# Modulation vectors at the entry of a diffusion layer, made directly in columns

## The chip, the core and the metric

The kernel runs on one core of a Trainium2 chip. The metric is device time in microseconds (us). The engines are named as in the profile: PE (TensorE matmuls), PEld (its weight loads), DVE (VectorE), ACT (ScalarE), POOL (GpSimd) and SP (SyncE, which issues most transfers).

## What is computed

One layer: a token-mixing sub-layer (retention and SSD heads) and a mixture of experts. Only its entry matters here:

```python
act_c, act_cc = silu(c), silu(c_ctx)                 # two vectors of 1024
mod  = act_c  @ w_mod + b_mod                        # sh1, sc1, g1, sh2, sc2, g2 = split(mod, 6)
modc = act_cc @ w_mod + b_mod
h  = rmsnorm(x,   norm_pre_mix) * (1 + sc1)  + sh1   # 2048 tokens
hc = rmsnorm(ctx, norm_pre_mix) * (1 + sc1c) + sh1c  # 256 context tokens
q, k, v, g, z, xbc, dtf, dtb = split(h @ w_in)       # hc likewise
```

The first projection can't begin before sh1 and sc1 (2 x 1024 numbers, for both vectors) are known: they are sums over the first 2048 columns of `w_mod`, 8 MB of float32.

## The kernel before

`front` projects nine pairs of 128-token tiles. The context pair is turn 0; in it only k, v and dt are made. Tokens are transposed by `turn_x` into `xT` (PSUM), and `modulate(t, j)` on ACT applies the modulation per feature, since a feature is a partition there: 8 activations of 128x128 whose scale and bias are columns of `cols`, then one 128x1024 copy into `hh` (the high part). `low_h` on DVE subtracts to get the low part `hl`. Weights are split in the same way: `high_first` on ACT and `low_first` on DVE turn twelve 512 KB slices (`FIRST`, in the order k, v, q, four each) from a ring of 4 buffers `w_first` into `w_high` and `w_low`. `load_first(n)` on SP waits for `low_first(n - 4)`.

How `cols` is made before. SP loads `c` and `c_ctx` as columns (4 bytes per element), four 2 MB slabs `wm[0..3]` of 512 columns each (shift, shift, scale, scale), then the norm weights and biases, again as columns of 4-byte elements. PE multiplies each slab by `c_both` (each vector repeated 64 times as stationary operand): 8 matmuls of 512 columns per slab. DVE copies each sum out (`leave_row`); 16 matmuls of 2 columns turn the rows into columns (L825, one bank); four small DVE operations (L952 to L956) add bias and norm weight. A float32 matmul is two instructions in the profile.

Orders written out by hand, which the prediction follows:

- ACT: silu, `square(0, 0..1)`, `high_first` 0 to 5, wait for `cols`, `modulate(0, 0)`, `high_first` 6 and 7, `modulate(0, 1)`, `high_first` 8 to 11, `high(0)`, then `square(1, 0)`.
- DVE: ... `low_first` 0 to 5, `cols`, `low_h(0, 0)`, `low_first` 6 and 7, `low_h(0, 1)`, `low_first` 8 to 11, `low(0)`, `norm(1, 0)`.
- SP: w_mod, x of turn 0, norm and bias columns, `load_first` 0 to 11, `load_w(0)`, `load_rope(0)`, `load_x(1)`.
- PE: slabs 0 and 1, `turn_x(0, 0)`, slabs 2 and 3, the 16 turning matmuls, `turn_x(0, 1)` (waits until `modulate(0, 0)` has read `xT`), k0, k1, `turn_x(1, 0)` (`TURN_X` puts it after k1), v0, v1, `turn_x(1, 1)`, dt, then turn 1.

Of the kernel before, what the change touches and what calls it, by code (L numbers as in the profile page):

```python
# [20 lines left out]
F32 = mybir.dt.float32  # L21
# [190 lines left out]
def front(nc, kit, io, g, dram):  # L212
# [5 lines left out]
    OUT = 2 * P + 2  # L218
    NS = NT * SH
    QUARTERS = 4  # L220
    NMOD = 4
# [38 lines left out]
    with ExitStack() as st:  # L260
        wh, wl = g["w_high"], g["w_low"]
        wdt = kit.sb("w_dt", [P, KD, 32], F32R, stack=st)
        hh_at = nc.sbuf_base
        hh = kit.sb("hT_high", [P, 2, KD, 2 * P], F32R, stack=st)
        hl_at = nc.sbuf_base
# [4 lines left out]
        ccol = kit.sb("ccol", [P, 2, KD], stack=st)  # L270
        ncol = kit.sb("ncol", [P, KD], stack=st)
        bcol = kit.sb("bcol", [P, 2, KD], stack=st)
        under = nc.sbuf_base
        tok = kit.sb("tok", [P, 2, 4 * 512], stack=st)
        rope_at = nc.sbuf_base
# [4 lines left out]
        hraw = place("hT_whole", [P, KD, P])  # L280
        dtr = place("dt_out", [32, 2 * P])

        wm = [kit.at(f"w_mod{t}", [P, KD, 512], at) for t, at in enumerate((g["w_high_at"], g["w_low_at"], hh_at, hl_at))]
        shift_scale = kit.at("shift_scale", [P, NMOD * 512], g["w_high_at"])
        w_first = kit.at("w_first", [P, RING, 2, 512], under)
        both = kit.at("c_both", [P, KD, P], rope_at)

        place = kit.places(g["w_high_at"])
        chb = place("ch", [P, NCH, EXT])
# [27 lines left out]
        wm_in = kit.landing("w_mod_in", NMOD)  # L317
# [4 lines left out]
        spread = kit.counter("c_spread", 2)  # L322
        row_acc = kit.counter("mod_row_acc")
        row = kit.counter("mod_row")
        turned_mod = kit.counter("mod_columns_turned")
        cols = kit.counter("mod_columns_ready", 4)
# [69 lines left out]
        def _(sp):  # L396
# [72 lines left out]
            for n, src in enumerate((io["c"].rearrange("a d -> (a d)"), io["c_ctx"])):  # L469
                sp.dma_start(ccol[:, n, :], src.rearrange("(k p) -> p k", p=P), allow_slow_non_contiguous=True).then_inc(c_in.sem(0), 16)  # L470
            msrc = io["w_mod"].rearrange("o (k p) (n f) -> n p (o k) f", p=P, f=512)
            sp.dma_start(wm[0][:], msrc[0]).then_inc(wm_in.sem(0), 16)
            sp.dma_start(g["ident"][:, :], io["ident"]).then_inc(ident_in.sem(0), 16)
            load_x(0)
            for t in range(1, NMOD):
                sp.dma_start(wm[t][:], msrc[t]).then_inc(wm_in.sem(t), 16)
            sp.dma_start(ncol[:, :], io["norm_pre_mix"].rearrange("o (k p) -> p (o k)", p=P), allow_slow_non_contiguous=True).then_inc(cols_in.sem(0), 16)
            sp.dma_start(bcol[:].rearrange("p a k -> p (a k)"), io["b_mod"][:, 0:2 * D].rearrange("o (k p) -> p (o k)", p=P), allow_slow_non_contiguous=True).then_inc(cols_in.sem(0), 16)
            for n in range(len(FIRST)):
                load_first(n)  # L480
            load_w(0)
            sp.wait_ge(row_acc.sem, row_acc.at(NMOD - 1))
            load_rope(0)
            load_x(1)
            load_w(1)
# [102 lines left out]

        @block.gpsimd
        def _(pool):  # L590
            nc.gpsimd.memset(g["neghalf"][:], -0.5).then_inc(consts.sem, 1)
# [12 lines left out]
            nc.gpsimd.memset(chb[:, :, EXT - 2:EXT], 0.0).then_inc(padded.sem, 1)  # L604

        @block.scalar
        def _(act):
# [53 lines left out]
            act.wait_ge(c_in.sem(0), c_in.at(0))  # L661
            nc.scalar.activation(g["csil"][:], ccol[:], ACT.Silu).then_inc(csilu.sem, 1)
# [8 lines left out]
            modulate(0, 1)  # L671
            for n in range(8, len(FIRST)):
                high_first(n)
            high(0)
# [86 lines left out]
        def _(pe):  # L761
# [13 lines left out]
            def free(p, t, o):  # L775

                before = [(p, t, q) for q in made(p, t) if q % NB == o % NB and q < o]
                if not before and t:
                    before = [(p, t - 1, q) for q in made(p, t - 1) if q % NB == o % NB]
                if not before and p:  # L780
                    before = [(0, LAST_TURN, q) for q in made(0, LAST_TURN) if q % NB == o % NB]
                if before:
                    left(pe, *before[-1])
                elif p == 0 and t == 0:
                    pe.wait_ge(cols.sem, cols.at(0))

            def products(p, s, o):
                c, j = OUTS[p][o]
# [21 lines left out]
                        m = nc.tensor.matmul(bank, h[:, s, k, span], (wh if high_ else wl)[:, PLACE[c], k], start=(k == 0 and n == 0), stop=(k == KD - 1 and n == 2))  # L810
                return m

            pe.wait_ge(spread.sem, spread.at(0))
            for t in range(NMOD):
                pe.wait_ge(wm_in.sem(t), wm_in.at(0))
                for k in range(KD):
                    m = nc.tensor.matmul(acc[:, t], both[:, k], wm[t][:, k], start=(k == 0), stop=(k == KD - 1))
                m.then_inc(row_acc.sem, 1)
                if t == 1:
                    pe.wait_ge(ident_in.sem(0), ident_in.at(0))  # L820
                    turn_x(0, 0)
            for t in range(NMOD):
                pe.wait_ge(row.sem, row.at(t))
                for b in range(4 * t, 4 * t + 4):
                    m = nc.tensor.matmul(acc[:, NMOD, 2 * b:2 * b + 2], shift_scale[:, b * P:(b + 1) * P], g["ident"][:, 0:65:64], start=True, stop=True)  # L825
            m.then_inc(turned_mod.sem, 1)
            turn_x(0, 1)
            for t in range(NGR):
                if t:
# [50 lines left out]
        def _(dve):  # L880
# [65 lines left out]
            leave_row(3)
            low_first(5)
            turned_cols = acc[:, NMOD, 0:32].rearrange("p (a k c) -> p a k c", a=2, c=2)
            dve.wait_ge(cols_in.sem(0), cols_in.at(0))
            dve.wait_ge(turned_mod.sem, turned_mod.at(0))  # L950
            for n in range(2):
                V.tensor_tensor(g["cols"][:, n], turned_cols[:, n], bcol[:, n, :, None].to_broadcast([P, KD, 2]), ALU.add).then_inc(cols.sem, 1)  # L952
            dve.wait_ge(cols.sem, 2)
            V.tensor_scalar(g["cols"][:, 1], g["cols"][:, 1], 1.0, None, ALU.add).then_inc(cols.sem, 1)
# [1632 lines left out]
```

## Time and profile before

| | |
|---|---|
| three runs, median | 2426.53 us (2424.98 to 2428.33) |
| the profiled execution | 2426.86 us, its span 2425.2 us |
| PE busy | 2209.7 us, 91% of the span |
| DVE, ACT, POOL busy | 1399.5, 1056.5, 645.2 us |
| first projection matmul of the context | starts at 51.67 us |
| first matmul of v | starts at 66.64 us |

The page gives the busy time of each engine, the costliest groups, and the chain that ended last. The change lies in the first 3% of the span, so a reader has to go to the timeline (instructions in order of time, merged where they follow each other), the waits, and the sums of short stretches with the granted clock of TensorE.

### The profile page before, as it was taken

The numbers are of one execution on the slowest core, as the hardware profiler recorded it, in microseconds if no ns is written. First come the engines' busy times: TensorE is split into PE (matmuls) and PEld (weight loads), VectorE is DVE, ScalarE is ACT, GpSimd is POOL, SyncE is SP. The second block draws the span as 40 slices with busy tenths as digits, with TensorE's granted clock in tenths as the row PEclk, the third lists the DMA queues.
The fourth block names the chain that finished last, engine by engine and source line by source line (L and its number), as shares of the span: only waits on it lengthen the run. The fifth ranks groups of instructions, "written<-read, shape, count | busy, mean of one in ns | idle before, by whom it ended". The sixth has DMA issues, their size and how long they took to land. (4 is left out here: it accounts for less than half of the span.)

```text
span 2425.2 us, 35328 instructions
## 1 busy us (share of the span) xinstructions
PE 2209.7 (91%) x11572; PEld 1835.8 (76%) x11573; DVE 1399.5 (58%) x2063; ACT 1056.5 (44%) x1517; POOL 645.2 (27%) x646
## 2 busy tenths in 40 slices
PE   7999999999997769997999839999999999999890
PEld 4788888899997658886888737777777777777770
DVE  3422222376555658886577745855666664647776
ACT  3332232243223136665222225745666664546763
POOL 0000000000000648886122232222333333223213
PEclk9999999999998979998999869999999999999995
DMA  8542333656553976664553245987988887758997
GB/s 280 191 157 97 125 122 155 180 160 199 167 176 98 368 272 220 224 221 171 182 192 139 105 143 149 350 277 217 309 257 257 277 250 229 230 165 256 349 349 293
DMA packets 302556, 518.78 MB, mean 214 GB/s; under 512 B 38486, under 2 KB 211062, under 8 KB 297704
## 3 DMA queue, kind: packets, MB, share of 16 engines
q1 hardware_dynamic: 276040, 439.52, 53.5%
q0 software_dynamic: 17216, 44.60, 8.4%
q10 hardware_dynamic: 9216, 33.56, 3.4%
q8 instruction: 51, 0.84, 0.2%
q14 instruction: 33, 0.27, 0.0%
HBM read 397.28 MB, written 129.09 MB: 217 GB/s over the span
## 5 line engine op out<-in xcount | busy, mean ns | idle before, releaser
L2385 DVE TENSOR_TENSOR e_w_low<-e_w_whole,e_w_high 128x2048 fp32r<-128x2048 f32 x192 | 431.2, 2288 | 92.3 <-ACT e_w_high L2337 91.2
L2337 ACT ACTIVATE e_w_high<-e_w_whole 128x2048 fp32r<-128x2048 f32 x192 | 356.4, 1907 | 24.6 <-PEq L1680 12.0
L2291 PE MATMUL e_pG<-e_w_high,e_xT 128*128 128x512 f32 x768 | 305.2, 397 | 1.2 <-ACT e_xT L2330 1.2
L2292 PE MATMUL e_pG<-e_w_low,e_xT 128*128 128x512 f32 x768 | 305.1, 397 | 0.0
L810 PE MATMUL proj_acc<-w_high,hT_high 128*128 128x512 f32 x672 | 264.3, 393 | 3.8 <-DVE hT_low L892 3.8
L810 PE MATMUL proj_acc<-w_low,hT_high 128*128 128x512 f32 x672 | 262.7, 391 | 0.0
L810 PE MATMUL proj_acc<-w_high,hT_low 128*128 128x512 f32 x672 | 262.6, 391 | 0.0
L2310 PE MATMUL e_pY<-e_w_high,e_hT 128*128 128x512 f32 x768 | 224.7, 404 | 0.0
L2295 PE MATMUL e_pG<-e_w_high,e_xT 128*128 128x512 f32 x768 | 195.6, 397 | 0.0
L1076 DVE SCALAR_TENSOR_TENSOR conv_out<-ch,cw,conv_out 128x258 f32<-128x258 f32 x288 | 120.4, 482 | 94.4 <-ACT conv_out L721 94.2
L2291 PEld LDWEIGHTS e_pG<-e_w_high,e_xT 128*128 128x128 f32 x768 | 145.2, 189 | 37.0 <-issue 1.6
L2310 PEld LDWEIGHTS e_pY<-e_w_high,e_hT 128*128 128x128 f32 x768 | 141.5, 189 | 41.1 <-issue 10.0
L2292 PEld LDWEIGHTS e_pG<-e_w_low,e_xT 128*128 128x128 f32 x768 | 145.2, 189 | 35.5
L2295 PEld LDWEIGHTS e_pG<-e_w_high,e_xT 128*128 128x128 f32 x768 | 144.6, 188 | 35.1
L800 PE MATMUL proj_acc<-hT_high,w_high 128*128 128x256 f32 x576 | 164.2, 285 | 0.0
L800 PE MATMUL proj_acc<-hT_high,w_low 128*128 128x256 f32 x576 | 163.7, 284 | 0.0
L800 PE MATMUL proj_acc<-hT_low,w_high 128*128 128x256 f32 x576 | 163.7, 284 | 0.0
L810 PEld LDWEIGHTS proj_acc<-w_high,hT_high 128*128 128x128 f32 x672 | 126.9, 189 | 30.1 <-DVE hT_low L892 4.5
L810 PEld LDWEIGHTS proj_acc<-w_high,hT_low 128*128 128x128 f32 x672 | 126.7, 188 | 26.6
L810 PEld LDWEIGHTS proj_acc<-w_low,hT_high 128*128 128x128 f32 x672 | 126.9, 189 | 25.4
L1888 PE MATMUL r_py<-r_w_high,r_yT 128*128 128x512 f32 x512 | 145.1, 400 | 0.0
L2394 DVE SCALAR_TENSOR_TENSOR e_hid<-e_sg,e_rows_held,e_pG 128x256 f32<-128x256 f32 x96 | 45.7, 476 | 163.6 <-ACT e_sg L2342 154.9
(290 smaller groups left out, 4160.8 us busy)
## 6 DMA issues: line engine op xcount, KB each, us to landing
e_w_whole<-in_moe_w_gate_dram SPq DMA_DIRECT2D x64, 1024.0 KB, 8.2
e_w_whole<-in_moe_w_up_dram SPq DMA_DIRECT2D x64, 1024.0 KB, 11.0
e_w_whole<-in_moe_w_down_dram SPq DMA_DIRECT2D x64, 1024.0 KB
by_token<-tok SPq DMA_DIRECT2D x32, 512.0 KB, 3.6
w_in_raw<-in_w_mod_dram SPq DMA_DIRECT2D x32, 512.0 KB, 3.7
m_tok<-by_token SPq DMA_DIRECT2D x16, 768.0 KB, 5.5
s_kv<-by_token SPq DMA_DIRECT2D x20, 512.0 KB, 5.7
modulated_high<-hT_high SPq DMA_DIRECT2D x9, 1024.0 KB, 3.9
```

The costliest lines, as they stand in the source:

```text
L800: m = nc.tensor.matmul(bank[:, b * 2 * P:(b + 1) * 2 * P], a[:, PLACE[c], k, w], h[:, s, k], start=(k == 0 and n == 0), stop=(k == KD - 1 ...
L810: m = nc.tensor.matmul(bank, h[:, s, k, span], (wh if high_ else wl)[:, PLACE[c], k], start=(k == 0 and n == 0), stop=(k == KD - 1 and n = ...
L1076: V.scalar_tensor_tensor(out=v[:, c], in0=chb[:, c, k:k + OUT], scalar=cw[:, k, c:c + 1], in1=v[:, c], op0=ALU.mult, op1=ALU.add).then_inc ...
L1888: m = nc.tensor.matmul(py[:, s, n], yT[:, s, part, k], with_[:, k, n * 512:(n + 1) * 512], start=(k == 0 and part == 0 and with_ is wh), s ...
L2291: nc.tensor.matmul(pG[:, half], xT[:, 0, k], wh[:, half, w], start=(k == 0), stop=False)
L2292: nc.tensor.matmul(pG[:, half], xT[:, 0, k], wl[:, half, w], start=False, stop=False)
L2295: m = nc.tensor.matmul(pG[:, half], xT[:, 1, k], wh[:, half, k * 512:(k + 1) * 512], start=False, stop=(k == KD - 1))
L2310: m = nc.tensor.matmul(pY[:, n], hT[:, part, k], with_[:, 2, c0:c0 + 512], start=(k == 0 and part == 0 and with_ is wh), stop=(k == DE // ...
L2337: nc.scalar.activation(wh[:, third, part], raw[:, third, part], ACT.Copy).then_inc(whs.sem, 1)
L2385: nc.vector.tensor_tensor(wl[:, third, part], raw[:, third, part], wh[:, third, part].bitcast(F32), ALU.subtract).then_inc(wls.sem, 1)
L2394: nc.vector.scalar_tensor_tensor(out=hid[:, half * 256:(half + 1) * 256], in0=sg[:, half], scalar=held[:, 1, 2:3].bitcast(F32), in1=pG[:, ...
```

## The change

- `c` and `c_ctx` are loaded as 8 rows of 128 each (512 bytes per row) and turned by one PE transpose; bias and norm weights as 24 rows, turned by another. No transfer of 4-byte elements is left.
- The slabs come in the order shift 0, scale 0, shift 1, scale 1 (`MODS`), each as two halves of 1 MB (4 of the 8 feature blocks k), with a semaphore per half.
- `mod_products`: the weights are the stationary operand and the two vectors the moving one, two columns wide; the result lands in columns. Per slab 4 blocks x 8 k = 32 products. The two halves of a slab have sums of their own, which DVE adds.
- For slab 1 PE makes only block 0; blocks 1 to 3 are summed by DVE (`scale_sums`: 16 operations of 128x384), and six matmuls against a column of ones add over the partitions.
- `cols` is made in two halves (features 0 to 511, then 512 to 1023), and the first context tile is modulated and split in two halves, `modulate_half` and `low_half`.
- `low_first` 4 and 5 now stand behind the second half of `cols`, and 6 and 7 behind `low_h(0, 1)`.

```diff
-            pe.wait_ge(spread.sem, spread.at(0))
-            for t in range(NMOD):
-                pe.wait_ge(wm_in.sem(t), wm_in.at(0))
-                for k in range(KD):
-                    m = nc.tensor.matmul(acc[:, t], both[:, k], wm[t][:, k], start=(k == 0), stop=(k == KD - 1))
-                m.then_inc(row_acc.sem, 1)
...
+            def mod_products(i, blocks):
+                for half in range(2):
+                    pe.wait_ge(wm_in.sem(2 * i + half), wm_in.at(0))
+                    for b in blocks:
+                        at = 16 * (i % 2) + 8 * half + 2 * b
+                        for k in range(4 * half, 4 * half + 4):
+                            m = nc.tensor.matmul(acc[:, SUMS + i // 2, at:at + 2], wm[i][:, k, b * P:(b + 1) * P], g["csil"][:, :, k], start=(k % 4 == 0), stop=(k % 4 == 3))
+                return m
...
+            turn_rows(0, 0, 2 * KD)
+            pe.wait_ge(csilu.sem, csilu.at(0))
+            mod_products(0, range(4))
+            pe.wait_ge(cols_in.sem(0), cols_in.at(0))
+            turn_rows(1, 32, 32 + 3 * KD)
+            mod_products(BY_DVE, range(1))
+            turn_x(0, 0)
+            pe.wait_ge(ones_set.sem, ones_set.at(0))
+            pe.wait_ge(by_rows.sem, by_rows.at(0))
+            for b in range(3):
+                for c in range(2):
+                    at = 16 + 2 * (b + 1) + c
+                    m = nc.tensor.matmul(acc[:, SUMS, at:at + 1], scaled[:, c, b * P:(b + 1) * P], ones[:], start=True, stop=True)
+            m.then_inc(summed.sem, 1)
+            mod_products(2, range(4))
+            mod_products(3, range(4)).then_inc(summed.sem, 1)
             turn_x(0, 1)
```

ACT and DVE after the silu (`columns(half)` waits for `summed` and makes the half of `cols` in five small operations):

```diff
-            for n in range(6):
-                high_first(n)
-            act.wait_ge(cols.sem, cols.at(0))
-            modulate(0, 0)
-            for n in (6, 7):
+            modulate_half(0)
+            for n in range(4):
                 high_first(n)
+            modulate_half(1)
+            for n in (4, 5):
+                high_first(n)
             modulate(0, 1)
+            for n in (6, 7):
+                high_first(n)
...
+            scale_sums()
+            dve.wait_ge(c_turned.sem, c_turned.at(0, 2))
+            V.tensor_copy(bncol[:].rearrange("p a k -> p (a k)"), acc[:, 1, 0:3 * KD]).then_inc(bn.sem, 1)
+            dve.wait_ge(bn.sem, bn.at(0))
+            columns(0)
+            low_half(0)
             for n in range(4):
                 low_first(n)
...
+            columns(1)
+            low_half(1)
+            for n in (4, 5):
+                low_first(n)
+            low_h(0, 1)
             for n in (6, 7):
                 low_first(n)
-            low_h(0, 1)
```

## Rows read from the trace of the kernel before

**Rows 1.** Timeline of PE: start us, length us, line, operation, shape, count [idle before]

```profile
10.81 16.65 PE L817 MATMUL proj_acc<-w_mod,c_both 128*128 128x512 f32 x32 [10.81 <-DMA w_mod<-in_w_mod_dram]
...
28.18 13.90 PE L817 MATMUL proj_acc<-w_mod,c_both 128*128 128x512 f32 x32
41.91 3.63 PE L825 MATMUL proj_acc<-ident,shift_scale 128*128 128x2 f32 x32
49.41 1.94 PE L772 MATMUL xT<-ident,xt 128*128 128x128 f32 x8 [3.87 <-ACT hT_whole L627]
51.67 0.79 PE L810 MATMUL proj_acc<-w_high,hT_high 128*128 128x512 f32 x1 [0.32 <-DVE hT_low L892]
```

**Rows 2.** Timeline of DVE between the turned sums and turn 1

```profile
45.66 0.26 DVE L952 TENSOR_TENSOR cols<-proj_acc,bcol 128x16 f32<-128x16 f32 x2 [1.19 <-PE proj_acc L825]
...
50.39 1.23 DVE L892 TENSOR_TENSOR hT_low<-hT_whole,hT_high 128x1024 fp32r<-128x1024 f32 x1 [4.06 <-ACT hT_high L634]
51.53 2.35 DVE L929 TENSOR_TENSOR w_low<-w_first,w_high 128x1024 fp32r<-128x1024 f32 x2
56.16 1.23 DVE L892 TENSOR_TENSOR hT_low<-hT_whole,hT_high 128x1024 fp32r<-128x1024 f32 x1 [2.28 <-ACT hT_high L634]
```

**Rows 3.** Timeline of ACT in the same stretch

```profile
46.36 2.90 ACT L627 ACTIVATE hT_whole<-xT,cols 128x128 f32<-128x128 f32 x8 [3.15 <-DVE cols L956]
...
50.26 1.99 ACT L659 ACTIVATE w_high<-w_first 128x1024 fp32r<-128x1024 f32 x2
52.15 2.88 ACT L627 ACTIVATE hT_whole<-xT,cols 128x128 f32<-128x128 f32 x8
```

**Rows 4.** Timeline of SP's queue: the last slice of `w_first`, and x

```profile
53.91 0.37 SPq L467 DMA_DIRECT2D w_first<-in_w_in_dram  x1
...
56.18 0.90 SPq L406 DMA_DIRECT2D xt<-in_x_dram  x2
```

**Rows 5.** Transfers issued at 56.2: count, size, us from issue to landing

```profile
xt<-in_x_dram SPq DMA_DIRECT2D x1, 512.0 KB, 6.7
```

**Rows 6.** Timeline of PE between k1 and v0

```profile
65.79 1.10 PE L772 MATMUL xT<-ident,xt 128*128 128x128 f32 x8 [1.98 <-DVE xt L885]
```

**Rows 7.** All waits of PE from 60 to 110: us in total, times, longest

```profile
PE proj_acc L810 <- DVE hT_low L892: 3.5, 1, 3.5
PE xT L772 <- DVE xt L885: 2.0, 1, 2.0
```

**Rows 8.** The only wait of PE or PEld from 90 to 480

```profile
PEld xT L845 <- DMA dt_rows<-steps_by_channel: 0.6, 1, 0.6
```

**Rows 9.** Timeline of PE, a stretch of narrow matmuls late in the kernel

```profile
1387.17 1.97 PE L1899 MATMUL r_pT<-ident,r_h 128*128 128x128 f32 x8 [6.33 <-DVE r_h L2043]
1388.93 3.47 PE L1906 MATMUL r_pl<-r_wr,r_hT 128*128 128x36 f32 x16
...
1393.15 0.61 PE L1916 MATMUL r_pr<-o_summed,tri 128*128 128x32 f32 x2
1393.58 3.61 PE L1906 MATMUL r_pl<-r_wr,r_hT 128*128 128x36 f32 x16
```

**Rows 10.** Timeline of PE, 16-column matmuls between wide ones

```profile
472.58 4.19 PE L845 MATMUL xT<-dt_halves,dt_rows 32*128 32x16 f32 x36
```

**Rows 11.** Stretches: A:B length, busy time (count) by engine, PEclk, DMA share, GB/s

```profile
476.00:478.00 2.00, 2.00 (x14) 1.97 (x14) 0.00 (x0) 0.00 (x0) 0.00 (x0) 0.75 1.01 406
...
1394.00:1396.00 2.00, 2.00 (x11) 2.00 (x11) 1.72 (x10) 0.00 (x0) 0.97 (x1) 0.50 0.03 2
...
84.00:86.00 2.00, 2.00 (x6) 1.56 (x7) 2.00 (x2) 0.85 (x1) 0.00 (x0) 0.62 0.64 262
...
6.00:26.00 20.00, 15.19 (x29) 6.63 (x30) 2.20 (x3) 2.30 (x4) 1.91 (x5) 1.00 1.05 391
```

**Rows 12.** The first slab's transfer, issued at 2.06: count, size, us to landing

```profile
w_mod<-in_w_mod_dram SPq DMA_DIRECT2D x1, 2048.0 KB, 8.6
```

**Rows 13.** Groups of DVE by shape: count | busy us, mean ns

```profile
L1076 DVE SCALAR_TENSOR_TENSOR conv_out<-ch,cw,conv_out 128x258 f32<-128x258 f32 x288 | 120.4, 482 | 94.4 <-ACT conv_out L721 94.2
...
L1005 DVE SCALAR_TENSOR_TENSOR mod_part_sums<-w_in_raw,csil,mod_part_sums 128x1024 f32<-128x1024 f32 x28 | 35.9, 1284 | 0.0
```

More of the change, by code:

```diff
@@ L220, in front @@
     QUARTERS = 4
-    NMOD = 4
+    MODS = (0, 2, 1, 3)
+    BY_DVE = 1
+    SUMS = 4
     RING = 4
@@ L269, in front @@
         halves = kit.sb("dt_halves", [32, 16], stack=st)
-        ccol = kit.sb("ccol", [P, 2, KD], stack=st)
-        ncol = kit.sb("ncol", [P, KD], stack=st)
-        bcol = kit.sb("bcol", [P, 2, KD], stack=st)
+        crow = kit.sb("c_rows", [64, P], stack=st)
+        bncol = kit.sb("mod_columns", [P, 3, KD], stack=st)
         under = nc.sbuf_base
@@ L281, in front @@
         dtr = place("dt_out", [32, 2 * P])
-        wm = [kit.at(f"w_mod{t}", [P, KD, 512], at) for t, at in enumerate((g["w_high_at"], g["w_low_at"], hh_at, hl_at))]
-        shift_scale = kit.at("shift_scale", [P, NMOD * 512], g["w_high_at"])
+        wm = [kit.at(f"w_mod{i}", [P, KD, 512], at) for i, at in enumerate((hh_at, hl_at, g["w_low_at"], g["w_high_at"]))]
         w_first = kit.at("w_first", [P, RING, 2, 512], under)
-        both = kit.at("c_both", [P, KD, P], rope_at)
+        place = kit.places(rope_at)
+        scaled = place("scale_sums", [P, 2, 3 * P])
+        ones = place("ones", [P, 1])
         place = kit.places(g["w_high_at"])
@@ L316, in front @@
         cols_in = kit.landing("mod_columns_in", dmas=2)
-        wm_in = kit.landing("w_mod_in", NMOD)
+        wm_in = kit.landing("w_mod_in", 2 * len(MODS))
         first_in = kit.landing("w_first_in", RING)
@@ L321, in front @@
         csilu = kit.counter("c_silu")
[L322 to L326, printed above, removed]
+        c_turned = kit.counter("c_rows_turned", 2)
+        bn = kit.counter("mod_columns_copied")
+        ones_set = kit.counter("ones_set")
+        by_rows = kit.counter("scale_sums", 2 * KD)
+        summed = kit.counter("mod_columns_summed")
+        cols = kit.counter("mod_columns_ready", 5)
+        hm0 = kit.counter("hT_first_half_modulated")
+        hh0 = kit.counter("hT_first_half_high")
         consts = kit.counter("constants_set", 4)
@@ L467, in load_first, with load_mod @@
                 sp.dma_start(w_first[:, n % RING], wsrc[:, ks, COLUMN[c] * 512:(COLUMN[c] + 1) * 512]).then_inc(first_in.sem(n % RING), 16)
-            for n, src in enumerate((io["c"].rearrange("a d -> (a d)"), io["c_ctx"])):
-                sp.dma_start(ccol[:, n, :], src.rearrange("(k p) -> p k", p=P), allow_slow_non_contiguous=True).then_inc(c_in.sem(0), 16)
             msrc = io["w_mod"].rearrange("o (k p) (n f) -> n p (o k) f", p=P, f=512)
-            sp.dma_start(wm[0][:], msrc[0]).then_inc(wm_in.sem(0), 16)
+            def load_mod(i):
+                for half in range(2):
+                    ks = slice(half * 4, half * 4 + 4)
+                    sp.dma_start(wm[i][:, ks], msrc[MODS[i]][:, ks]).then_inc(wm_in.sem(2 * i + half), 16)
             sp.dma_start(g["ident"][:, :], io["ident"]).then_inc(ident_in.sem(0), 16)
+            sp.dma_start(crow[0:KD], io["c"].rearrange("a (k p) -> (a k) p", p=P)).then_inc(c_in.sem(0), 16)
+            sp.dma_start(crow[KD:2 * KD], io["c_ctx"].rearrange("(k p) -> k p", p=P)).then_inc(c_in.sem(0), 16)
+            load_mod(0)
+            sp.dma_start(crow[32:32 + 2 * KD], io["b_mod"][:, 0:2 * D].rearrange("o (k p) -> (o k) p", p=P)).then_inc(cols_in.sem(0), 16)
+            sp.dma_start(crow[32 + 2 * KD:32 + 3 * KD], io["norm_pre_mix"].rearrange("o (k p) -> (o k) p", p=P)).then_inc(cols_in.sem(0), 16)
             load_x(0)
[L475 to L478, printed above, removed]
+            for i in range(1, len(MODS)):
+                load_mod(i)
             for n in range(len(FIRST)):
@@ L481, in _ @@
             load_w(0)
-            sp.wait_ge(row_acc.sem, row_acc.at(NMOD - 1))
+            sp.wait_ge(summed.sem, summed.at(0))
             load_rope(0)
@@ L590, in _ @@
         def _(pool):
+            nc.gpsimd.memset(ones[:], 1.0).then_inc(ones_set.sem, 1)
             nc.gpsimd.memset(g["neghalf"][:], -0.5).then_inc(consts.sem, 1)
@@ L659, in high_first, with modulate_half @@
                 nc.scalar.activation(wh[:, PLACE[c], ks], w_first[:, n % RING], ACT.Copy).then_inc(fhs.sem, 1)
-            act.wait_ge(c_in.sem(0), c_in.at(0))
-            nc.scalar.activation(g["csil"][:], ccol[:], ACT.Silu).then_inc(csilu.sem, 1)
+            def modulate_half(half):
+                act.wait_ge(cols.sem, cols.at(half))
+                for k in range(4 * half, 4 * half + 4):
+                    m = nc.scalar.activation(hraw[:, k], xT[:, k], ACT.Identity,
+                                             bias=g["cols"][:, 0, k, 1:2], scale=g["cols"][:, 1, k, 1:2])
+                if half:
+                    m.then_inc(hTm.sem, 1)
+                    act.wait_ge(hTm.sem, hTm.at(0, 1))
+                else:
+                    m.then_inc(hm0.sem, 1)
+                    act.wait_ge(hm0.sem, hm0.at(0))
+                ks = slice(4 * half, 4 * half + 4)
+                nc.scalar.activation(hh[:, 0, ks, 0:P], hraw[:, ks], ACT.Copy).then_inc((hTh if half else hh0).sem, 1)
+            act.wait_ge(c_turned.sem, c_turned.at(0, 1))
+            nc.scalar.activation(g["csil"][:].rearrange("p a k -> p (a k)"), acc[:, 0, 0:2 * KD], ACT.Silu).then_inc(csilu.sem, 1)
             for j in range(2):
                 square(0, j)
-            for n in range(6):
+            act.wait_ge(xTd.sem, xTd.at(0, 1))
+            act.wait_ge(ssq.sem, ssq.at(0))
+            modulate_half(0)
+            for n in range(4):
                 high_first(n)
-            act.wait_ge(cols.sem, cols.at(0))
-            modulate(0, 0)
+            modulate_half(1)
+            for n in (4, 5):
+                high_first(n)
+            modulate(0, 1)
             for n in (6, 7):
                 high_first(n)
-            modulate(0, 1)
             for n in range(8, len(FIRST)):
@@ L784, in free @@
                 elif p == 0 and t == 0:
-                    pe.wait_ge(cols.sem, cols.at(0))
+                    pe.wait_ge(cols.sem, cols.at(1))
             def products(p, s, o):
@@ L811, in products @@
                 return m
-            pe.wait_ge(spread.sem, spread.at(0))
-            for t in range(NMOD):
-                pe.wait_ge(wm_in.sem(t), wm_in.at(0))
-                for k in range(KD):
-                    m = nc.tensor.matmul(acc[:, t], both[:, k], wm[t][:, k], start=(k == 0), stop=(k == KD - 1))
-                m.then_inc(row_acc.sem, 1)
[L819 to L825, printed above, removed]
@@ L826, in _, with turn_rows @@
-            m.then_inc(turned_mod.sem, 1)
+            def turn_rows(bank, lo, hi):
+                nc.tensor.transpose(acc[:, bank, 0:hi - lo], crow[lo:hi, :], g["ident"][lo:hi, lo:hi]).then_inc(c_turned.sem, 1)
+            def mod_products(i, blocks):
+                for half in range(2):
+                    pe.wait_ge(wm_in.sem(2 * i + half), wm_in.at(0))
+                    for b in blocks:
+                        at = 16 * (i % 2) + 8 * half + 2 * b
+                        for k in range(4 * half, 4 * half + 4):
+                            m = nc.tensor.matmul(acc[:, SUMS + i // 2, at:at + 2], wm[i][:, k, b * P:(b + 1) * P], g["csil"][:, :, k], start=(k % 4 == 0), stop=(k % 4 == 3))
+                return m
@@ new lines, in _ @@
+            pe.wait_ge(ident_in.sem(0), ident_in.at(0))
+            pe.wait_ge(c_in.sem(0), c_in.at(0))
+            turn_rows(0, 0, 2 * KD)
[7 more added lines that the diff above has]
+            pe.wait_ge(by_rows.sem, by_rows.at(0))
@@ L929, in low_first, with scale_sums @@
                 V.tensor_tensor(wl[:, PLACE[c], ks], w_first[:, n % RING], wh[:, PLACE[c], ks].bitcast(F32), ALU.subtract).then_inc(fls.sem, 1)
-            def leave_row(t):
-                dve.wait_ge(row_acc.sem, row_acc.at(t))
-                V.tensor_copy(shift_scale[:, t * 512:(t + 1) * 512], acc[:, t]).then_inc(row.sem, 1)
+            def scale_sums():
+                for k in range(KD):
+                    if k % 4 == 0:
+                        dve.wait_ge(wm_in.sem(2 * BY_DVE + k // 4), wm_in.at(0))
+                    for c in range(2):
+                        part, scale = wm[BY_DVE][:, k, P:4 * P], g["csil"][:, c, k:k + 1]
+                        if k == 0:
+                            V.tensor_scalar(scaled[:, c], part, scale, None, ALU.mult).then_inc(by_rows.sem, 1)
+                        else:
+                            dve.wait_ge(by_rows.sem, 2 * (k - 1) + c + 1)
+                            V.scalar_tensor_tensor(out=scaled[:, c], in0=part, scalar=scale, in1=scaled[:, c], op0=ALU.mult, op1=ALU.add).then_inc(by_rows.sem, 1)
@@ new lines, in columns @@
+            def columns(half):
+                ks = slice(4 * half, 4 * half + 4)
+                sums = acc[:, SUMS + half, 0:32].rearrange("p (a h k c) -> p a h k c", a=2, h=2, c=2)
+                dve.wait_ge(summed.sem, summed.at(half))
+                for a in range(2):
+                    V.tensor_tensor(g["cols"][:, a, ks], sums[:, a, 0], bncol[:, a, ks, None].to_broadcast([P, 4, 2]), ALU.add).then_inc(cols.sem, 1)
+                for a in range(2):
+                    n = 4 if half or a != BY_DVE else 1
+                    to = g["cols"][:, a, 4 * half:4 * half + n]
+                    dve.wait_ge(cols.sem, cols.at(half, a + 1))
+                    V.tensor_tensor(to, sums[:, a, 1, 0:n], to, ALU.add).then_inc(cols.sem, 1)
+                to = g["cols"][:, 1, ks]
+                dve.wait_ge(cols.sem, cols.at(half, 4))
+                V.scalar_tensor_tensor(out=to, in0=to, scalar=1.0, in1=bncol[:, 2, ks, None].to_broadcast([P, 4, 2]), op0=ALU.add, op1=ALU.mult).then_inc(cols.sem, 1)
@@ L935, in _, with low_half @@
+            def low_half(half):
+                if half:
+                    dve.wait_ge(hTh.sem, hTh.at(0, 1))
+                else:
+                    dve.wait_ge(hh0.sem, hh0.at(0))
+                ks = slice(4 * half, 4 * half + 4)
+                m = V.tensor_tensor(hl[:, 0, ks, 0:P], hraw[:, ks], hh[:, 0, ks, 0:P].bitcast(F32), ALU.subtract)
+                if half:
+                    m.then_inc(hTl.sem, 1)
             dve.wait_ge(csilu.sem, csilu.at(0))
-            for n in range(2):
-                V.tensor_copy(both[:, :, n * 64:(n + 1) * 64], g["csil"][:, n, :, None].to_broadcast([P, KD, 64])).then_inc(spread.sem, 1)
@@ L946, in _ @@
[L946 to L954, printed above, removed]
@@ L955, in _ @@
-            dve.wait_ge(cols.sem, 3)
-            V.tensor_tensor(g["cols"][:, 1], g["cols"][:, 1], ncol[:, :, None].to_broadcast([P, KD, 2]), ALU.mult).then_inc(cols.sem, 1)
-            low_h(0, 0)
+            columns(1)
[3 more added lines that the diff above has]
+            low_h(0, 1)
             for n in (6, 7):
                 low_first(n)
-            low_h(0, 1)
             for n in range(8, len(FIRST)):
```

4 lines of the change are left out of this document (removed).

## Prediction

> **What bounds the kernel now.** The page comes first: PE is busy for 91% of the span, so a delay of PE at the entry is paid in full unless some later wait of PE takes it up. I then read the timeline of PE from the start, next those of DVE, ACT and SP in the same stretch, then all waits of PE up to 480 us, and last the clock where matmuls are narrow.
>
> The timeline of PE [rows 1] shows two runs of slab matmuls, 41.9 us for the turning, a pause until ACT has modulated, and the first projection at 51.67. The modulation is an open chain: cols on DVE from 45.66 [rows 2], 8 activations on ACT from 46.36 [rows 3], low part on DVE from 50.39 to 51.62 [rows 2]. After k0 and k1 PE stands still once more, for 1.98 us until 65.79, waiting for the normalised x of turn 1 [rows 6]. Among the waits there is one more of 3.5 us, for the low part of turn 1 [rows 7], and then none of PE but 0.6 us up to 480 us [rows 8]. So what counts is when `turn_x(1, 0)` can start, now 65.79. Whatever moves that start moves the end.
>
> Two chains meet there. By PE: 51.67 plus k0 and k1, 12.14 us, gives 63.81 (65.79 less 1.98). By SP: `load_first(11)` waits for `low_first(7)`, which ends at 51.53 + 2.35 = 53.88 [rows 2]; it is issued at 53.91, x at 56.18 [rows 4], x lands 6.7 us later [rows 5], and squares, root and scaling bring us to 65.79. From the end of `low_first(7)` to `turn_x(1, 0)` it takes 11.9 us. This second chain is late by 1.98 us and rules already before.
>
> **The clock.** A slab's 8 products are 16 instructions of 512 columns. The run from 28.18 makes 32 in 13.90 us (0.43 each), the one from 10.81 takes 16.65 [rows 1]: some 6 or 7 of its instructions took twice as long, so TensorE began at the lower level (1.2 GHz) and rose after 5 to 6 us of wide matmuls. The printed clock of 1.00 in that stretch has no record behind it; the lengths decide. After the change there is no wide matmul before the projections. What do narrow ones do? The 36 instructions of 16 columns from 472.58 keep PE busy for 4.19 us [rows 10], and right at their end the clock of 476 to 478 is 0.75 [rows 11], which means a fall to the lower level. From 1387.17 to 1397.2 PE makes transposes and matmuls of 32 and 36 columns nearly without a gap [rows 9], at clock 0.50 all the way; the stretch 1394 to 1396 shows it, with PE and PEld busy for all 2.00 us [rows 11]. Narrow matmuls neither hold nor raise the clock here, though PE looks full. The new stream has 2 columns, narrower than any of these.
>
> The Trainium skill speaks against this reading (TensorE: Matmul & The Clock Gate, "Why this matters for your kernels"): keep TensorE continuously busy and it gets to its full clock, whatever the number of matmuls. By that rule the products would run at 2.4 GHz for most of the time. It is the first rival below.
>
> **The new stream on PE, step by step.** At the lower level two narrow instructions start 0.43 us apart (1393.15 to 1393.58) and eight transposes take 1.76 us (1387.17 to 1388.93) [rows 9]: 0.215 and 0.22 each. At full clock 32 two-column instructions take 3.63 us, 0.11 each [rows 1]. So the spacing doubles with the clock and doesn't depend on the columns. Taking 0.213 (16 instructions in 3.61 us with a last one of about 0.4 [rows 9]):
>
> - Start. The first slab lands 8.6 us after its issue at 2.06 [rows 12], at 10.7; 1 MB at 391 GB/s [rows 11] is 2.7 us, so its first half is there at about 8.0; three short issues now stand ahead instead of two. I take 8.1 (7.6 to 8.8). The vectors' rows and their silu are ready by then.
> - Slab 0: 32 products, 64 instructions, 13.7 us, to 21.8. Second transpose 0.3. Block 0 of slab 1: 16 instructions, 3.4, to 25.5. `turn_x(0, 0)`: 8, 1.7, to 27.2. Six matmuls against ones: 12, 2.6, to 29.8.
> - Slabs 2 and 3: 128 instructions, 27.3 us, with the end's latency to 57.4.
>
> That is 228 instructions with `turn_x(0, 0)`, where there were 64 + 8 + 32 = 104. Call the end T = 57.4; it answers to 45.6 before. Not bound by DMA: 8 MB and x have landed by about 30.
>
> DVE's share: 16 operations of 128x384. Between 482 ns for 258 and 1284 ns for 1024 elements [rows 13] lies 0.61 us for 384, 9.8 us in all, started when half a slab has landed (about 16.3, by 391 GB/s) and ended near 26.2. PE asks for it at 27.2: hidden by 1 us. Without the cover it would cost its excess over that. Copying bias and norm columns, the first half of `cols`, its modulation, and slices 0 to 3 of the weights run on ACT and DVE while PE makes slabs 2 and 3: nothing. The rows in place of 4-byte columns free SP's queue earlier and let the slices follow at once; but they now wait in the ring for DVE anyway: nothing.
>
> From T on: five small DVE operations 0.85 (0.70 for four now), 4 of 8 activations 1.45, copy 0.6, low half 0.7, with the gaps T + 3.7, 2.2 us less than before (45.6 to 51.67 is 6.05). But `turn_x(0, 1)` may start only at T + 2.35 and takes 1.8: k0 starts at T + 4.1 = 61.5. Delay of k0: 9.8 us. k1 ends at T + 16.9.
>
> **The queue that is moved.** `low_first` 6 and 7 were ahead of `low_h(0, 1)`; now they are behind it, and 4 and 5 behind the second half of cols. ACT ends the second half at T + 2.95, slices 4 and 5 at T + 4.95 (1.99 us for two [rows 3]). `modulate(0, 1)` to the end of its low part is 52.15 to 57.39 now [rows 2, 3], 5.24 us: T + 10.2. Two low slices, 2.35 us: `low_first(7)` ends at T + 12.5 = 69.9, and `turn_x(1, 0)` follows 11.9 us later at 81.8. Against 65.79 that is 16.0 us. k1 has ended at 74.3: PE stands still for 7.5 us, where it was 1.98, and 6.2 us of the loss are this change of order.
>
> Clock again: pauses of 3.5 and 6.33 us are followed by the lower level (84 to 86 at 0.62, after the first; 0.50 after the second) [rows 7, 9, 11], the one of 1.98 us is not. After 7.5 us the transposes take 0.85 us more, and v0 runs at half speed for 2 us (the rise after 51.67) to 5.5 us (the first rise), half of which is lost: 1.9 to 3.5 in all, I take 2.6. The half-speed start of k0 is absorbed by the pause.
>
> Sum: 16.0 + 2.6 = 18.6 us. All that follows v0 keeps its distances (the 3.5 us wait lies behind `turn_x(1, 1)` as before). The profiled execution took 2426.86, 1.66 over its span and 0.33 over the median; the sum is made on it and carried to the median: 2426.5 + 18.6 = 2445.1.
>
> **Rivals.** About 0.2%, 4.9 us, can be told from no change.
>
> A, the narrow stream raises the clock as the first wide one did. Then 25 instructions at the lower level to 13.4, the rest of slab 0 at 0.11 to 17.7, the sum of DVE ready at 26.2, 140 instructions, T = 41.8. `low_first(7)` ends at 54.3, 0.4 after now, and the pause before x still drops the clock: +3.0, 2429.5 (2427 to 2433), no change that can be told. For it: PE is as dense as it can be. Against it: both narrow stretches. It decides from the point where the clock rises inside slab 0; a rise only at the start of slab 3 makes T 6.7 us earlier and gives 2438. Chance 0.08.
>
> B, the upload of x doesn't end last. Then the delay is that of k0, 9.8 us plus up to 2 of clock: 2437. It needs the chain of 11.9 us to shrink below 4.4, or T + 12.5 to come far earlier; the orders in the code speak against it. Chance 0.08.
>
> C, the narrow stream is dearer than 0.213 because each product adds to the same two columns, or DVE's sums come late. The 36-column matmuls add as well and keep the spacing; at 10% more 228 instructions give 5 us, late sums 1 to 3: 2450 (2449 to 2456). Chance 0.10.
>
> D, the change pays as meant: the first half of the work is ready early and PE never waits. It needs both the full clock and x before k1's end. Chance 0.02, some 2420.
>
> **How the numbers follow.** My forecast has 0.72 with 2441 to 2449, from T (56.8 to 58.5) and the clock (1.9 to 3.5). Below 2434 lie A and D, above 2453 part of C: the range is 2434 to 2453. Faster 0.02, the same 0.07 (most of A), slower 0.91.
>
> **What would show it.** In the new profile: the two-column instructions start 0.21 apart, clock 0.50 until the context's projections; `summed` done at 57 and k0 at 61 to 62; `low_first(7)` ending near 70; a wait of PE for the scaled x of about 7.5 us ending near 82. Wrong would be a spacing of 0.11 (A), or v0 following k1 at once (B).

## The result, and the profile after

| | before | after |
|---|---|---|
| median | 2426.56 us (4 runs) | 2443.97 us (4 runs, 2443.21 to 2448.63) |
| ratio | | 1.0069, 95% interval 1.0057 to 1.0081 |
| the profiled execution | 2426.86 us | 2448.63 us, the slowest of the four |
| first projection matmul | 51.67 us | 60.51 us |
| `turn_x(1, 0)` | 65.79 us | 80.37 us |
| first matmul of v | 66.64 us | 81.99 us |

The change costs 17.4 us by the medians; 18.6 were forecast. The timeline of PE, after (start us, length us, line, operation, shape, count [idle before]):

```profile
7.58 13.78 PE L852 MATMUL proj_acc<-csil,w_mod 128*128 128x2 f32 x64 [3.01 <-DMA w_mod<-in_w_mod_dram]
...
21.52 3.57 PE L852 MATMUL proj_acc<-csil,w_mod 128*128 128x2 f32 x16
24.95 1.95 PE L802 MATMUL xT<-ident,xt 128*128 128x128 f32 x8
26.69 2.56 PE L869 MATMUL proj_acc<-ones,scale_sums 128*128 128x1 f32 x12
29.11 27.45 PE L852 MATMUL proj_acc<-csil,w_mod 128*128 128x2 f32 x128
58.92 1.94 PE L802 MATMUL xT<-ident,xt 128*128 128x128 f32 x8 [2.37 <-ACT hT_whole L676]
60.51 0.77 PE L840 MATMUL proj_acc<-w_high,hT_high 128*128 128x512 f32 x1
...
80.37 1.97 PE L802 MATMUL xT<-ident,xt 128*128 128x128 f32 x8 [7.91 <-DVE xt L931]
```

From 7.58 to 56.56 PE is never idle and yet late: 128 instructions take 27.45 us, 0.214 each, which is the spacing of the lower level in [rows 9]. Before, DVE could begin `cols` at 45.66 [rows 2]; now it begins the second half at 56.59. The last line answers to [rows 6]: the pause has grown from 1.98 to 7.91 us.

The stretches (length, busy and count for PE, PEld, DVE, ACT, POOL, then PEclk, DMA share, GB/s):

```profile
14.00:16.00 2.00, 2.00 (x11) 2.00 (x11) 1.28 (x3) 0.00 (x0) 1.03 (x2) 1.00 1.05 387
...
76.00:78.00 2.00, 0.00 (x0) 0.00 (x0) 0.58 (x2) 0.52 (x1) 0.00 (x0) 0.50 1.08 364
...
84.00:86.00 2.00, 2.00 (x7) 1.52 (x6) 1.94 (x4) 1.97 (x5) 0.00 (x0) 0.50 0.94 386
```

The 1.00 of the first stretch has no clock record behind it (the first is a rise at 62.2); the count tells the level: 11 narrow instructions in 2 us, as many as at 0.50 in [rows 11], where 2.4 GHz gives some 20, as experiments below show. In the pause the clock falls, at 75.9, and v0 begins at half speed, until a rise at 86.1.

DVE, after, with the first sums, the late slices and the scaled x:

```profile
16.47 7.49 DVE L988 SCALAR_TENSOR_TENSOR scale_sums<-w_mod,csil,scale_sums 128x384 f32<-128x384 f32 x14
...
56.59 0.24 DVE L995 TENSOR_TENSOR cols<-proj_acc,mod_columns 128x8 f32<-128x8 f32 x2 [18.71 <-PE proj_acc L852]
...
60.42 2.36 DVE L975 TENSOR_TENSOR w_low<-w_first,w_high 128x1024 fp32r<-128x1024 f32 x2 [0.25 <-ACT w_high L671]
65.25 1.23 DVE L938 TENSOR_TENSOR hT_low<-hT_whole,hT_high 128x1024 fp32r<-128x1024 f32 x1 [2.47 <-ACT hT_high L646]
66.39 4.62 DVE L975 TENSOR_TENSOR w_low<-w_first,w_high 128x1024 fp32r<-128x1024 f32 x4
...
79.56 0.75 DVE L931 TENSOR_SCALAR xt<-xt,stat 128x1024 f32<-128x1024 f32 x1 [2.98 <-POOL stat L209]
```

`low_first` 6 and 7 are the first two of the four from 66.39, so slice 7 ends near 68.74; SP issues `load_first(11)` at 68.78 and x of turn 1 at 71.41:

```profile
68.78 0.37 SPq L472 DMA_DIRECT2D w_first<-in_w_in_dram  x1
...
71.41 0.43 SPq L411 DMA_DIRECT2D xt<-in_x_dram  x1
```

As a measure of the entry alone I use the next `turn_x`, that of turn 2, from which on PE has no pause for a long time. Before it starts at 107.48, after at 125.65: a delay of 18.17 us, which stays the same up to 448 us. After the change, and before it:

```profile
125.65 1.03 PE L802 MATMUL xT<-ident,xt 128*128 128x128 f32 x8
```

```profile
107.48 1.03 PE L772 MATMUL xT<-ident,xt 128*128 128x128 f32 x8
```

The dt turn then waits 1.04 us for its transfer, and at the matmuls of [rows 9] the delay is 18.97 (1406.14 less 1387.17). The profiled execution of after loses a further 3 us behind that point, among the experts; it is the slowest of the four, the others took 4 to 5 us less, and nothing below rests on that stretch.

### The profile page after: what moved, and what is told of

The parts are those of the page before. It is cut to its first block and busy times, and to the rows that moved or that the text cites. A ratio compares the mean times of both kernels' runs of the same rounds, so it can differ in the third digit from the quotient of the medians.

```text
span 2447.0 us, 35607 instructions
## 1 busy us (share of the span) xinstructions
PE 2227.9 (91%) x11698; PEld 1870.1 (76%) x11699; DVE 1405.0 (57%) x2081; ACT 1056.1 (43%) x1518; POOL 640.9 (26%) x647
```

## The experiments

Whole times of one kernel scatter by some microseconds, so each run is also read at the entry, by the start of turn 2's `turn_x` ("entry": less 107.48). The ratio stands beside it.

| run | last sum made | pause before x | entry, us | ratio to before |
|---|---|---|---|---|
| after | 56.6 | 7.9 | +18.2 | 1.0069 |
| e1_order | 56.5 | 0.6 | +8.2 | 1.0036 (1.0021 to 1.0051) |
| e2_early | 56.6 | none | +7.6 | 1.0037 (1.0025 to 1.0050) |
| e4_warm | 55.5 | 7.1 | +15.2 | one execution, 2439.6 us |
| e3_wide | 43.3 | 7.8 | +2.1 | 1.0017 (1.0006 to 1.0027) |
| e8_wide_pe | 40.2 | 6.9 | -0.4 | 1.0017 (1.0008 to 1.0026) |
| e9_wide_early | 43.2 | none | -4.5 | 0.9996 (0.9986 to 1.0006) |
| e5_all | 39.2 | none | -9.6 | 0.9979 (0.9969 to 0.9988) |
| e6_before_x | 45.1 | none | -1.6 | 1.0006 (0.9993 to 1.0018) |
| e7_share | 64.6 | 6.1 | +23.9 | one execution, 2454.0 us |
| e10_w32 | 64.4 | 6.2 | +23.9 | one execution, 2458.6 us |
| e11_w64 | 64.5 | 6.4 | +24.5 | one execution, 2459.0 us |

My theory has two parts: the slow stream (narrow matmuls at the lower clock) and the order of the weight slices. The rivals: the spacing is set by something other than the clock, and the pause by something other than the order.

**The order of the slices.** e1_order restores it, e2_early puts all eight slices into the time in which ACT and DVE wait for PE:

```diff
-            for n in range(4):
+            for n in range(6):          # e2_early: range(8)
                 high_first(n)
             modulate_half(1)
-            for n in (4, 5):
+            for n in (6, 7):            # e2_early: none
                 high_first(n)
             modulate(0, 1)
-            for n in (6, 7):
-                high_first(n)
...
```

and the same for `low_first` on DVE.

> The changed kernel with slices 4 and 5 split ahead of the second half of cols and 6 and 7 ahead of the second tile's modulation, as they stood relative to each other before. My theory (the order of the slices costs 6 us, and the long pause before x drops the clock for another 2.8): low_first(7) ends near 62.7 instead of 68.7, PE's pause before turn_x(1, 0) shrinks from 7.9 to about 2 us and the clock stays up; 2435 us. Rival (x comes late for another reason, the order is free): pause of about 8 us, 2444.

> The changed kernel with all of slices 0 to 7 split ahead of the second half of cols, in the time in which ACT and DVE wait for PE. My theory: x of turn 1 lands long before k1 ends, no pause at all, turn_x(1, 0) near 72.3; what is left is the delay of k0, 8.8 us, less the old pause of 2: 2433 us. Rival as for e1_order: 2444. If only ACT's and DVE's load counted, e1_order and e2_early would be alike.

PE in e1_order, with slices 6 and 7 on DVE, then PE in e2_early:

```profile
29.00 27.45 PE L850 MATMUL proj_acc<-csil,w_mod 128*128 128x2 f32 x128
...
74.22 1.10 PE L800 MATMUL xT<-ident,xt 128*128 128x128 f32 x8 [0.61 <-DVE xt L929]
...
60.30 2.36 DVE L973 TENSOR_TENSOR w_low<-w_first,w_high 128x1024 fp32r<-128x1024 f32 x2 [0.25 <-ACT w_high L671]
```

```profile
73.42 1.03 PE L800 MATMUL xT<-ident,xt 128*128 128x128 f32 x8
```

The narrow stream is unchanged to the hundredth, and `turn_x(1, 0)` comes 6.15 us earlier with the old order (80.37 to 74.22): slice 7 ends at 62.66, as expected. The transposes take 1.10 us instead of 1.97: the clock has stayed up. Together 9.9 us at the entry. The pause is 0.6 us where about 2 were expected, because k1 ended later, at 73.6: in both runs the clock rose some 2.5 us later than in after, at 64.7 and 64.5 (after: 62.2), though k0 starts at about the same time. So in e2_early, where PE has no pause left, `turn_x(1, 0)` comes only 0.8 us earlier still, at 73.42 and not near 72.3. The rival, 2444 for both, is out: the medians are 2435.75 and 2434.71 us. What remains, 7.6 us, is left to the slow stream.

**The clock.** e3_wide makes the same products with 128 moving columns:

```diff
+        wide = kit.at("c_wide", [P, KD, 64, 2], g["w_high_at"] - 3 * KD * 512 * 4)
...
+            for a in range(2):
+                V.tensor_copy(wide[:, :, :, a], g["csil"][:, a, :, None].to_broadcast([P, KD, 64])).then_inc(widened.sem, 1)
...
-m = nc.tensor.matmul(acc[:, SUMS + i // 2, at:at + 2], wm[i][:, k, b * P:(b + 1) * P], g["csil"][:, :, k], ...)
+m = nc.tensor.matmul(acc[:, SUMS + i // 2, at:at + 128], wm[i][:, k, b * P:(b + 1) * P], wide[:, k].rearrange("p r a -> p (r a)"), ...)
```

Each product overwrites the spare columns of the one before; the first two are what is used.

> The changed kernel with a moving operand of 128 columns (each vector repeated 64 times, made by two DVE copies) in the products; the weights loaded, the number of instructions and the results used are the same. My theory (the narrow stream runs at the lower clock, its spacing is that of the weight loads): the clock rises about 5 us into the stream, spacing goes from 0.213 to 0.11, the second half of cols is summed near 41 instead of 56.5, 2427 to 2431 us. Rival (the spacing of 0.213 is set by adding to the same two columns or by the loads, whatever the clock): still 56.5, 2444. Second rival (128 columns cost more than the load that hides them): later than 56.5, over 2444.

PE in e3_wide, and its stretches:

```profile
7.72 8.95 PE L854 MATMUL proj_acc<-c_wide,w_mod 128*128 128x128 f32 x64 [4.01 <-DMA w_mod<-in_w_mod_dram]
...
24.16 2.23 PE L871 MATMUL proj_acc<-ones,scale_sums 128*128 128x1 f32 x12 [3.78 <-DVE scale_sums L990]
26.25 17.04 PE L854 MATMUL proj_acc<-c_wide,w_mod 128*128 128x128 f32 x128
...
66.81 1.97 PE L804 MATMUL xT<-ident,xt 128*128 128x128 f32 x8 [7.82 <-DVE xt L933]
```

```profile
14.00:16.00 2.00, 2.00 (x20) 2.00 (x20) 1.27 (x3) 0.07 (x1) 0.94 (x2) 1.00 1.06 389
26.00:28.00 2.00, 2.00 (x10) 2.00 (x11) 0.60 (x5) 0.75 (x3) 0.00 (x0) 0.50 1.08 392
```

The same 64 instructions take 8.95 us instead of 13.78, 20 of them in 2 us instead of 11; a record gives the rise at 11.0. So the spacing follows the clock, and 128 columns hide behind the load. After the pause of 3.78 us for VectorE's sums the clock is down again (10 in 2 us) from 24.7 to 31.5; half of these 6.8 us is lost, some 3 us. The last sum comes 13.3 us earlier than in after. The second rival is out. Of the first, the loads are out: they are the same, and the spacing has halved. Adding to the same two columns is left, since the sums are 128 columns wide here; the next run keeps the two columns.

e4_warm raises the clock ahead of the two-column stream, with 28 instructions of 128 columns:

```diff
             turn_rows(0, 0, 2 * KD)
+            for _ in range(14):
+                nc.tensor.matmul(acc[:, 2, 0:P], g["ident"][:, :], g["ident"][:, :], start=True, stop=True)
             pe.wait_ge(csilu.sem, csilu.at(0))
```

> The changed kernel with 14 extra matmuls of 128 columns (identity by identity, into a free bank) while PE waits for the first half slab, 3 to 9 us. My theory: the clock rises around 8 to 12 us, the first two-column products run at 0.11, then the clock falls again within some us although PE never pauses, and the second half of cols comes at 54 to 56.5. Rival (a stream without pauses holds the clock once it is up): 0.11 to the end, second half summed near 42.

```profile
3.64 5.37 PE L859 MATMUL proj_acc<-ident 128*128 128x128 f32 x28
8.85 11.47 PE L852 MATMUL proj_acc<-csil,w_mod 128*128 128x2 f32 x64
```

```profile
8.00:10.00 2.00, 2.00 (x21) 2.00 (x20) 0.00 (x0) 0.00 (x0) 0.00 (x0) 1.00 1.07 398
10.00:12.00 2.00, 2.00 (x17) 2.00 (x16) 0.00 (x0) 0.45 (x1) 0.00 (x0) 0.81 1.01 399
12.00:14.00 2.00, 2.00 (x11) 2.00 (x11) 0.27 (x1) 1.84 (x4) 0.76 (x2) 0.50 1.05 390
```

Two-column products, each adding to the same two columns, do run 0.11 apart while the clock is up. It falls at 11.2 in the middle of the stream, with PE and PEld busy for the whole of each stretch, and from there the spacing is 0.213. So the adding isn't the cause, and a dense narrow stream neither raises nor holds the clock here. The entry is 3.0 us earlier than after's.

Where does narrow end? e10_w32 and e11_w64 have 32 and 64 moving columns, with all of slab 1 on PE:

> e8_wide_pe with 32 moving columns instead of 128. Theory A (the clock follows how much of the time columns stream through the array, a load doesn't count): 32 columns are too few, the clock stays down and the 256 instructions of the slabs take 0.213 each, last sum near 64. Theory B (any stream wider than a few columns does): as e8_wide_pe, last sum near 40.

> e8_wide_pe with 64 moving columns instead of 128. Between the two: under theory A it may go either way, up (last sum near 40) or down (near 64), or in turns; under B near 40.

The products of slabs 1 to 3 in e10_w32, in e11_w64 with one stretch, and in e8_wide_pe (128 columns):

```profile
23.43 41.01 PE L854 MATMUL proj_acc<-c_wide,w_mod 128*128 128x32 f32 x192
```

```profile
23.47 41.06 PE L854 MATMUL proj_acc<-c_wide,w_mod 128*128 128x64 f32 x192
...
40.00:42.00 2.00, 2.00 (x11) 2.00 (x11) 1.45 (x2) 2.00 (x3) 0.00 (x0) 1.00 0.00 0
```

```profile
18.60 21.60 PE L854 MATMUL proj_acc<-c_wide,w_mod 128*128 128x128 f32 x192
```

192 instructions in 41.0, 41.1 and 21.6 us: with 32 and 64 columns PE stays at the lower level for 57 us without a pause (11 instructions in 2 us; the 1.00 again has no record behind it), with 128 it rises. The last sums come at 64.4 and 64.5, where Theory A of those expectations has 64; Theory B, near 40, is out. That tells which widths stayed low here, not why: the reason that Theory A gives was not tested apart, and widths between 64 and 128 were not tried.

**VectorE's share.** e7_share gives it back to PE with two columns, e8_wide_pe with 128; in both `scale_sums` and the matmuls against ones are left out, and PE makes the rest:

```diff
-            mod_products(BY_DVE, range(1))
             turn_x(0, 0)
-            pe.wait_ge(by_rows.sem, by_rows.at(0))
...
+            mod_products(1, range(4)).then_inc(summed.sem, 1)
```

> The changed kernel, two moving columns as it is, with all four blocks of slab 1 made by PE and none by VectorE. Theory (PE's weight loads at the lower clock are the bound, so the share that VectorE takes off it is worth its instructions): 48 products' instructions more and 12 fewer for the ones, 36 x 0.213 = 7.7 us: second half of cols summed near 64.2, turn_x(1, 0) near 88. Rival (VectorE's share only changes places with a wait): 56.5 as now.

```profile
23.64 40.96 PE L852 MATMUL proj_acc<-csil,w_mod 128*128 128x2 f32 x192
```

The last sum comes at 64.6, 8.0 us later than after's. Of these, 0.4 is a later start of the stream (7.94, after: 7.58), and 7.7 were expected: at the lower clock the share is worth just PE's instructions.

> e3_wide with all four blocks of slab 1 made by PE, none by VectorE. Theory: in e3_wide PE stood 3.8 us for VectorE's sums and then ran at the lower clock from 24.7 to 31.5; without that wait the clock stays up, the second half of cols is summed near 39.5 instead of 43.3 although PE does 36 more instructions, and the start of v comes 4 us earlier: 2427 us. Rival (the share of VectorE pays at any clock): later than e3_wide by up to 4 us, 2435.

The last sum is at 40.2, 3.1 us earlier than in e3_wide, and the entry 2.5 us earlier, where 4 were expected for v: the clock rose 2.0 us later (5.3 us behind the start of the same stream instead of 3.3), which took 1 us back. The whole time doesn't show the gain: 2430.35 us against 2427 expected, and 1.0017 for both. The rival, up to 4 us later than e3_wide, is out. At full clock the share is a loss at the entry: PE waits for it, 3.8 us, and then pays for the fallen clock.

**Both repairs.** 

> e3_wide and e2_early together: 128 moving columns, and slices 0 to 7 split ahead of the second half of cols. Theory (the two losses are separate): k0 starts near 47, no pause after k1, turn_x(1, 0) near 58.7 where it was 65.8 before the change: 2419 to 2421 us. Rival (the early slices get in the way of cols now that PE is fast): k0 no earlier than in e3_wide by more than a microsecond and a pause left, 2425 or more.

This one missed: 2424.6 us, not 2419 to 2421. There is no pause after k1, but `turn_x(1, 0)` starts at 61.50 and not near 58.7. PE is done with the sums at 43.2, while DVE is still at slices 6 and 7:

```profile
42.73 2.51 DVE L975 TENSOR_TENSOR w_low<-w_first,w_high 128x1024 fp32r<-128x1024 f32 x2 [0.92 <-ACT w_high L673]
45.16 0.23 DVE L995 TENSOR_TENSOR cols<-proj_acc,mod_columns 128x8 f32<-128x8 f32 x2
...
47.48 1.94 PE L802 MATMUL xT<-ident,xt 128*128 128x128 f32 x8 [4.25 <-ACT hT_whole L678]
61.50 1.04 PE L802 MATMUL xT<-ident,xt 128*128 128x128 f32 x8
```

`cols` waits 2 us behind them, PE stands for 4.25 us, and the clock drops: k0 starts at 49.07, expected near 47. It is the rival's mechanism, though not its pause. The two repairs don't add up: e3_wide alone takes 16.0 us off after's entry and e2_early 10.6, which would leave -8.5, and both together leave -4.5. An order that is free while PE is slow costs when PE is fast.

e5_all takes slices 0 to 4 ahead, leaves VectorE's share out, and puts x of turn 1 ahead of the q slices, which nobody needs before turn 1:

```diff
-            for n in range(len(FIRST)):
+            for n in range(8):
+                load_first(n)
+            load_x(1)
+            load_rope(0)
+            for n in range(8, len(FIRST)):
                 load_first(n)
             load_w(0)
-            sp.wait_ge(summed.sem, summed.at(0))
-            load_rope(0)
-            load_x(1)
```

with `square(1, j)` on ACT and `norm(1, j)` on DVE ahead of slices 8 to 11.

> 128 moving columns, all of slab 1 on PE, slices 0 to 4 ahead of the second half of cols, and x of turn 1 ahead of the q slices on SP, ACT and DVE. Theory: second half summed near 39.5, k0 near 43, no pause, v0 near 56 instead of 66.6: about 2415 us, faster than both kernels. Rival (by then another chain ends last, such as the low part of the second tile or the slices): v0 at 60 or later, 2420 or more.

```profile
17.58 21.60 PE L857 MATMUL proj_acc<-c_wide,w_mod 128*128 128x128 f32 x192
41.87 1.94 PE L807 MATMUL xT<-ident,xt 128*128 128x128 f32 x8 [2.69 <-ACT hT_whole L679]
55.11 1.03 PE L807 MATMUL xT<-ident,xt 128*128 128x128 f32 x8
```

`turn_x(1, 0)` starts at 55.11 instead of 65.79, as the theory has it; 2420.89 us (11 runs), 0.9979 of before: faster than both kernels, though 6 us more than the 2415 I expected, which is the time of the rival and not its mechanism.

> The kernel before, with nothing but x of turn 1 (transfer, squares, scaling) put ahead of the q slices. Theory: the pause of 1.98 us before turn_x(1, 0) goes, the rest stays: 2424.6 us, 2 us less than before. Rival (the pause is bound by something else or turns up later): as before.

```profile
63.10 1.03 PE L776 MATMUL xT<-ident,xt 128*128 128x128 f32 x8
```

In the kernel before, the same move alone takes the pause away (entry 1.6 us earlier), but the whole time doesn't tell it from before: 1.0006, 0.9993 to 1.0018, where 2 us less were expected. So moving x doesn't make e5_all's gain by itself. Nor do the wide products by themselves (e8_wide_pe, 1.0017): it needs both, and how much each gives there was not taken apart.

## Why the prediction held, point by point

- Start of the stream: 8.1 predicted, 7.58 measured. The first half slab landed 5.3 us after its issue.
- 228 instructions at 0.213: right. T was put at 57.4 and came at 56.56; 0.5 of the 0.8 us is the start.
- VectorE's sums: mis-sized. 9.8 us were put for 16 operations, by durations; they took 8.15 (15.81 to 23.96), since the 14 that add start 0.535 us apart. The cover was 2.7 us and not 1, and it hid them.
- k0 at 61.5: 60.51. It was bound by `turn_x(0, 1)` after the first tile's modulation, as said. (T + 3.7 is 2.35 us less than the 6.05 of before, not 2.2; nothing rests on it.)
- `low_first(7)` at 69.9: 68.74. From there to `turn_x(1, 0)` 11.63 us, taken as 11.9. The delay of `turn_x(1, 0)` is thus 14.6 us where the sum has 16.0: the term is 1.4 too large.
- The pause: 7.5 predicted, 7.91 measured. Both its ends came earlier than forecast: `turn_x(1, 0)` by 1.4 us, and k1's end, put at T + 16.9 = 74.3, by 1.8 us (72.46). T + 4.1 and the 12.14 of k0 and k1 would have made 73.6. The part that is due to the order, 6.2 in the sum, is 6.15 by e1_order.
- Clock after the pause: mis-sized the other way. The entry shows 18.17 less 14.58, 3.6 us, against 2.6 taken and an upper end of 3.5. Transposes at half speed gave 0.8 and v0 until the rise at 86.1 2.0. The last 0.9 had no term in the sum: the low stretch around the next pause, that of 3.5 us, was 6.8 us long, where it had been 3.4.
- The two errors cancel: 16.0 + 2.6 = 18.6 against 14.6 + 3.6 = 18.2, and 17.4 by the medians. The chain is the one that was forecast; that the total came so close is in part luck.
- Rival A (the stream raises the clock): wrong for two columns, and for 32 and 64. The Trainium skill's rule (TensorE: Matmul & The Clock Gate, "Why this matters for your kernels") that a continuously busy TensorE gets to its full clock agrees with the runs of 128 columns and not with narrower ones, though the profile shows PE busy in both. Had the narrow stream raised the clock, T would have been near 42, as e3_wide with 43.3 shows.
- Rival B (x not last) was out by the pause of 7.91. Its price, 2437, left out that the old pause of 1.98 us would go too: e2_early, where x isn't last, has 7.6 us at the entry and 2434.7. Of rival C nothing showed: adding to the same two columns costs nothing at either level (0.11 in e4_warm, as for the products of [rows 1] that don't add, and 0.213), and VectorE's sums were early. D's two conditions, the full clock and x before k1's end, are met in e9_wide_early but for the stretches behind its two waits, and it is no faster than before; e5_all, with VectorE's share gone and fewer slices ahead of `cols`, comes to D's 2420.
- Still open in part: by the medians the kernels with an early entry give some of it back. e5_all has -9.6 at the entry and -5.7 by the medians, e8_wide_pe -0.4 and +4. The profiled executions lose little of it on the way: at the transposes of [rows 9] (1387.17 before) e5_all is at 1378.64, 8.5 us ahead, e9_wide_early at 1382.63, 4.5 ahead as at its entry, and e8_wide_pe at 1387.69, 0.5 behind. So no more than 1.1 us goes by then. What comes after it was profiled once for each kernel, and the scatter of whole times is as large as what is missing.

## What to carry to other kernels

A matmul with a few moving columns costs a weight load, two of them in float32, and here streams of 2, 32 and 64 columns left TensorE at 1.2 GHz: count the instructions of such a stream at twice the spacing seen at full clock, or give it 128 moving columns, which cost nothing extra here. More would, by estimate: 512 columns take 0.43 us [rows 1], so 128 take 0.11, just the spacing of the loads. When a wait moves, write down for each in-order queue what now stands behind it; here weight slices put behind two modulations delayed a transfer for the next turn by six microseconds. Work taken off a bound engine has to be weighed again when that engine gets faster: VectorE's share was worth 7.7 us in the slow stream and cost 2.5 us at the entry in the fast one.

## What was not expected of the hardware

- 64 moving columns, with PE and PEld busy for the whole of each stretch, still kept the lower level for 57 us; 128 columns rose within 3.3 us of the stream's start in e3_wide and 5.3 us in e8_wide_pe.
- The clock printed before the first record is 1.00 whatever the level; counts and lengths tell it (x11 against x20 in 2 us).
- Operations of DVE on 384 elements that add to one of two buffers in turn start 0.535 us apart, closer than the 0.61 interpolated from the durations of other shapes.
